# Moving 48 of 160 conditioning chunks from the first block into the second, with three panel places instead of six

## The edit

Of the 160 chunks 112 are made in the first block (`ADA_FIRST`), and 48 after panels of the second block: 26 in the mixer, 10 in the output projection, 12 in the queries. The chunk buffers stay in use, so the second block's panels go through three places: the ring's two and the second place of `CACT`, free once the last chunk of the first block's layers is made. The late chunks write their products over the chunk instead of into `junk`. The second block's conditioning vector is loaded after the first layer's store and activated in the second layer's input projection, and the store of the last gate moves behind the keys.

```diff
--- before.py
+++ after.py
@@ -85,6 +85,8 @@
 ADA = [3 * DC] * DEPTH + [6 * DC]
 ADA0 = [0, 3 * DC, 6 * DC]
 N_ADA = sum(ADA)
+ADA_WITH_LAT = ADA0[2] - 2 * DC
+ADA_FIRST = N_ADA - 2 * DC - 3 * DC
 
 
 COND = 2 * DC
@@ -161,11 +163,12 @@
         first_u = len(plan) - N_EXP // P
         first_2 = next(i for i, p in enumerate(plan) if p[0] == 2)
         ring_at = [RING, RING + PANEL, ADAR, ADAR + PANEL, CACT, CACT + PANEL]
+        SECOND = (0, 1, 5)
         dense_at = [RING, RING + PANEL, AR + 6144, CACT + D]
         cond_at = [CACT, CACT + D, AR + 8192, HL + 3 * D, HL + 7 * D]
         cond_slot = [n % COND_SLOTS for n in range(COND - 4)] + [0, 1, 2, 0]
         cond_before = [[k for k in range(n) if cond_slot[k] == cond_slot[n]] for n in range(COND)]
-        slot_of = [None] * COND + [i % SLOTS if i < first_2 else (i - first_2 + SLOTS) % len(ring_at) for i in range(COND, first_u)]
+        slot_of = [None] * COND + [i % SLOTS if i < first_2 else SECOND[(i - first_2) % len(SECOND)] for i in range(COND, first_u)]
         for j in range(QUAD):
             slot_of[COND + j] = j
         first_1 = next(i for i, p in enumerate(plan) if p[0] == 1)
@@ -439,13 +442,17 @@
                 before, at = at, at + w
                 ada_after[first + j] = round(chunks * at / sum(weights)) - round(chunks * before / sum(weights))
 
-        spread(COND, 46, [0] * 5 + [1.1] * 12 + [1.4] * 18 + [0] * 2)
-        spread(COND + 37, 14, [1] * 6 + [0])
-        spread(COND + 44, 32, [1] * 14 + [0] * 2)
-        for j, n in enumerate([2] * 5 + [1] * 12 + [2] * 4 + [1] * 16):
+        spread(COND, 42, [0] * 5 + [1.2] * 12 + [1.35] * 18 + [0] * 2)
+        spread(COND + 37, 3, [0] * 3 + [1] * 3 + [0])
+        spread(COND + 44, 19, [1] * 14 + [0] * 2)
+        for j, n in enumerate([0] * 3 + [1] * 25 + [0] + [1] * 7 + [0]):
             ada_after[COND + 60 + j] = n
-        spread(COND + 97, 9, [1] * 6 + [0])
-        spread(COND + 104, N_ADA - 2 * DC - 147, [1] * 13 + [0] * 3)
+        spread(COND + 97, 4, [0] * 3 + [1] * 3 + [0])
+        spread(COND + 104, ADA_FIRST - 100, [1] * 13 + [0] * 3)
+        for j, n in enumerate([0] + [1, 1, 0, 1] * 2 + [0, 1, 0, 1] + [0, 1, 0] + [1, 1, 0] * 6 + [1] * 5 + [0] * 3):
+            ada_after[first_2 + j] = n
+        spread(first_2 + 42, 10, [1] * 14 + [0] * 2)
+        spread(first_2 + 58, 12, [0] + [1] * 12 + [0] * 3)
 
         g = COND
         X = region(AR, DC, T2)
@@ -493,6 +500,8 @@
             st = gemm(g, 37, in_proj)
             if layer == 0:
                 begun["next"], st["quad"], st["ahead"] = st, QUAD, 2 * QUAD
+            if layer == 1:
+                st["post"] = "c2"
             g += 37
             stage("load_g", x=G1, chunks=(0, 8), engines=("sp",))
             sl = slice(lo, T2)
@@ -557,9 +566,6 @@
             for i in range(2):
                 stage("load_g", x=G2[i], chunks=(8 + 4 * i, 12 + 4 * i), engines=("sp",))
 
-            if layer == 0:
-                stage("load_c2", engines=("sp",))
-
             def mla_kq(h, q=q, kn=kn, qr=qr, kr=kr):
                 return [(q[:, h, :], kn[h // 4][:, h % 4, :]), (qr[:, h // 2, :], kr_odd if h % 2 else kr)]
 
@@ -579,8 +585,6 @@
                                              for a, b, s in ((0, S, CTX), (S, T2, LAT)) if a >= lo])]
 
             summed = gemm(g, DC, out_proj)
-            if layer == 0:
-                summed["post"] = "c2"
             first = summed["outs"][0]["half"]
             mla["feeds"], summed["after_split"] = summed, 16 * (layer + 1)
             summed["ahead"] = next(i for i in range(HALVES) if (first + i) % HALVES == HALVES - 1)
@@ -589,7 +593,9 @@
             if layer == DEPTH - 1:
                 for o in summed["outs"]:
                     o["gained"] = ("final_g", out_chunk(o["n"] - summed["outs"][0]["n"]))
-            stage("store_x", x=X, gate=layer == DEPTH - 1, engines=("sp",))
+            stage("store_x", x=X, engines=("sp",))
+            if layer == 0:
+                stage("load_c2", engines=("sp",))
 
 
         X = X[:, :, S:T2]
@@ -688,6 +694,7 @@
 
         keys = gemm(g, 1, pkeys)
         keys["choose"], keys["upto"] = 0, queries["k"]
+        stage("store_gate", engines=("sp",))
         g += 1
 
         def dense(p, at):
@@ -830,7 +837,7 @@
                 holder = holder_of[i]
                 if holder is None or holder < COND + QUAD <= first_2 <= i:
                     if i >= first_2:
-                        sp.wait_ge(ada_used, N_ADA - 2 * DC)
+                        sp.wait_ge(ada_used, ADA_WITH_LAT)
                     elif slot_of[i] == SPARE:
                         gr = stages_norm1["groups"][0]
                         sp.wait_ge(x_out, 16 * nout)
@@ -868,11 +875,12 @@
                     begin(sp, "sp", st)
                     sp.dma_start(xstore.rearrange("p (c t) -> p c t", c=DC), st["x"][:, :, S:T2]).then_inc(x_out, 16)
                     nout += 1
-                    if st["gate"]:
-                        a = ADA0[2] + 5 * DC
-                        with nc.allow_non_contiguous_dma(reason="one column of the gates becomes a row"):
-                            sp.dma_start(gate2_d.rearrange("o (c p) -> p (o c)", p=P),
-                                         mod[:, a:a + DC, LAT:LAT + 1].rearrange("p a b -> p (a b)")).then_inc(gate2_out, 16)
+                elif st["kind"] == "store_gate":
+                    sp.wait_ge(ada_used, N_ADA - 2 * DC)
+                    a = ADA0[2] + 5 * DC
+                    with nc.allow_non_contiguous_dma(reason="one column of the gates becomes a row"):
+                        sp.dma_start(gate2_d.rearrange("o (c p) -> p (o c)", p=P),
+                                     mod[:, a:a + DC, LAT:LAT + 1].rearrange("p a b -> p (a b)")).then_inc(gate2_out, 16)
                 elif st["kind"] == "load_gain":
                     begin(sp, "sp", st)
                     for i in range(2):
@@ -914,7 +922,7 @@
                         sp.dma_start(cact[:, i, :], cvec[i:i + 1, :].broadcast_to([P, D])).then_inc(cvec_in, 16)
                 elif st["kind"] == "gemm":
                     gs = [o["g"] for o in st["outs"] if o["g"] is not None]
-                    ahead = len(ring_at) if max(gs, default=0) + 1 >= first_2 else SLOTS
+                    ahead = len(SECOND) if max(gs, default=0) + 1 >= first_2 else SLOTS
                     upto = min(max(gs) + 1 + ahead, first_u + SLOTS) if gs else nxt
                     if st.get("early"):
                         while nxt < len(plan):
@@ -1662,7 +1670,7 @@
                     act.wait_ge(cvec_in, 32)
                     act.activation(cact, cact, ACT.Silu).then_inc(cvec_ready, 1)
                     act.preload_act_table_set("natural_log_exp_and_others")
-                if st.get("post") == "c2" and p_ == 1:
+                if st.get("post") == "c2" and p_ == 2:
                     act.wait_ge(c2_in, 16)
                     act.activation(cact[:, 0, :], cact[:, 0, :], ACT.Silu).then_inc(cvec_ready, 1)
                     act.preload_act_table_set("natural_log_exp_and_others")
@@ -2163,7 +2171,7 @@
 
             both = a < ADA0[1] + 2 * DC
             for v_, m in ((0, CTX), (1, LAT)) if both else ((1 if a < ADA0[2] else 0, LAT),):
-                chain(dve.tensor_tensor_reduce(junk[:, :], w, cact[:, v_, :], 1.0, 0.0, ALU.mult, ALU.add,
+                chain(dve.tensor_tensor_reduce(junk[:, :] if n < ADA_FIRST else w, w, cact[:, v_, :], 1.0, 0.0, ALU.mult, ALU.add,
                                                mod[:, a, m:m + 1]))
             ns = slice(0, 2) if both else slice(1, 2)
             dve.tensor_scalar(mod[:, a, ns], mod[:, a, ns], bada[:, a:a + 1], None, ALU.add).then_inc(ada_used, 1)
@@ -2569,6 +2577,8 @@
                 recurrence(p_ - gates_done - 2)
                 if p_ >= LY0 + 1:
                     dve_gated(dve, p_ - LY0 - 1)
+                for j in range(o["ada"]):
+                    ada_chunk(dve, o["ada0"] + j, chain)
                 if p_ == LY0 + 6:
                     scaled, _ = dve_scaled2(dve, 0, chain)
                     for c in range(8):
```

## The program it belongs to

```python
# first block, for each of two layers
shift, scale, gate = jnp.split(sc @ w_ada[l] + b_ada[l], 3, axis=-1)
shift_c, scale_c, gate_c = jnp.split(sc_ctx @ w_ada[l] + b_ada[l], 3, axis=-1)
h_lat = rms_norm(x, norm_g[l]) * (1.0 + scale[:, None]) + shift[:, None]
h_ctx = rms_norm(xc, norm_g[l]) * (1.0 + scale_c) + shift_c
...
x = x + gate[:, None] * merge_groups(o_a, lat_a[3], o_b, lat_b[3], w_out[l])
...
# second block
mod = sc @ w_ada[l] + b_ada[l]
sh1, sc1, ga1, sh2, sc2, ga2 = jnp.split(mod, N_ADA, axis=-1)
h = _rmsnorm(x, g_mix[l]) * (1.0 + sc1[:, None, :]) + sh1[:, None, :]
mix = _hybrid_mixer(h, w_in[l], ...)
x = x + ga1[:, None, :] * mix
h = _rmsnorm(x, g_ffn[l]) * (1.0 + sc2[:, None, :]) + sh2[:, None, :]
x = x + ga2[:, None, :] * _peer(h, peer_w_q[l], peer_k1[l], peer_k2[l], peer_u[l], peer_v[l])
```

## Baseline

| | |
|---|---|
| time, median of three runs | 3216.02 us (3206.22 to 3217.96) |
| the profiled execution | 3216.67 us, its span 3214.9 us |
| TensorE busy | 2915.2 us (91%) |
| VectorE busy | 2459.4 us (77%) |
| ScalarE busy | 1230.5 us (38%) |
| DMA, mean | 291 GB/s |

### Its profile

How to read it: one execution, slowest core, us unless ns; L and a number is a source line. 1 busy time by engine, 2 the same in 40 slices (tenths; PEclk the granted TensorE clock), 3 DMA queues, 4 the chain that set the end, 5 groups by cost and what they waited for, 6 DMA issues and landing times.

```text
span 3214.9 us, 39706 instructions
## 1 busy us (share of the span) xinstructions
PE 2915.2 (91%) x15118; PEld 2329.1 (72%) x15118; DVE 2459.4 (77%) x3409; ACT 1230.5 (38%) x1885; POOL 714.9 (22%) x744
## 2 busy tenths in 40 slices
PE   7999999899999998999999999999999996756663
PEld 3677787777879997798999999888888885222221
DVE  2489996757878887588644655898989996988886
ACT  3332224444244345445535454444444442111111
POOL 0001100001310100051000000222222225777773
PEclk9999999999999999999999999999999998888877
DMA  9655673536859794377444544999999999999997
GB/s 392 262 209 195 253 287 128 197 118 249 314 217 339 285 369 170 150 283 268 155 148 145 184 171 159 415 413 416 403 417 405 414 396 367 390 409 409 409 410 311
DMA packets 164173, 934.87 MB, mean 291 GB/s; under 512 B 23824, under 2 KB 44560, under 8 KB 56720
## 3 DMA queue, kind: packets, MB, share of 16 engines
q0 software_dynamic: 75264, 503.46, 39.9%
q1 hardware_dynamic: 74896, 405.80, 32.4%
q10 hardware_dynamic: 13824, 23.07, 1.9%
HBM read 902.89 MB, written 29.37 MB: 290 GB/s over the span
## 4 chain that ended last, share of the span: by engine, by line
PE 65%; DVE 16%; DMA 8%; issue 4%; POOL 4%; ACT 2%; DVEq 0%; ACTq 0%; POOLq 0%; SPq 0%
PE psum L1310 32%; PE psum L1209 17%; DMA memh<-dots,memr 4%; DVE psum L2690 3%; DVE w_lo L1632 3%; PE psum L1507 3%; DVE junk L2166 2%; PE psum L1526 2%; PE psum L1260 2%; POOL memr L1077 2%; POOL memh L1065 1%; PE psum L1274 1%; DMA memr<-in_peer_v_dram,memr 1%; PE psum L1241 1%; PE psum L1448 1%
## 5 line engine op out<-in xcount | busy, mean ns | idle before, releaser
L1632 DVE TENSOR_TENSOR w_lo<-memr,w_hi 128x1024 fp32r<-128x1024 f32 x642 | 782.0, 1242 | 309.6 <-ACT w_hi L1625 309.0
L1625 ACT ACTIVATE w_hi<-memr 128x1024 fp32r<-128x1024 f32 x642 | 671.8, 1057 | 869.6 <-PE psum L1310 331.1
L1310 PE MATMUL psum<-h_hi,w_hi 128*128 128x512 f32 (+1 forms) x1600 | 558.0, 349 | 7.7 <-DVE w_lo L1632 7.2
L1310 PE MATMUL psum<-h_hi,w_lo 128*128 128x512 f32 (+1 forms) x1600 | 547.9, 342 | 0.0
L1310 PE MATMUL psum<-h_lo,w_hi 128*128 128x512 f32 (+1 forms) x1600 | 547.8, 342 | 0.0
L2166 DVE CUSTOM_DVE_ANT_0 junk<-memr 128x2048 bf16<-128x2048 f32 x208 | 486.9, 2341 | 38.0 <-DMA memr<-in_ada_dram 36.0
L1209 PE MATMUL psum<-w_hi,l_hi 128*128 128x512 f32 x1024 | 399.1, 390 | 3.9 <-DVE w_lo L1632 3.1
L1209 PE MATMUL psum<-w_hi,l_lo 128*128 128x512 f32 x1024 | 398.4, 389 | 0.0
L1209 PE MATMUL psum<-w_lo,l_hi 128*128 128x512 f32 x1024 | 398.4, 389 | 0.0
L1553 PE MATMUL psum<-memr,memh 128*128 128x512 f32 x448 | 246.0, 708 | 147.0 <-ACT memh L2085 118.3
L1044 POOL DMA_DIRECT2D memr<-in_ada_dram x160 | 86.6, 542 | 1188.8 <-DVE mod L2169 1060.6
(11 more groups left out here) (335 smaller groups left out, 4684.2 us busy)
## 6 DMA issues: line engine op xcount, KB each, us to landing
memr<-in_panels_dram SPq DMA_DIRECT2D x341, 1024.0 KB, 7.5
memr<-in_ada_dram POOLq DMA_DIRECT2D x160, 1024.0 KB, 5.2
dots<-sq ACTq DMA_DIRECT2D x64, 256.0 KB, 9.8
memh<-in_panels_dram SPq DMA_DIRECT2D x10, 1024.0 KB, 13.5
memr<-in_xin_dram SPq DMA_DIRECT2D x4, 1024.0 KB, 8.6
memr<-in_panels_dram SPq DMA_DIRECT2D x8, 512.0 KB, 16.1
gstore<-sq ACTq DMA_DIRECT2D x16, 256.0 KB, 2.8
memh<-gstore SPq DMA_DIRECT2D x2, 2048.0 KB, 8.0
```

The costliest lines, as they stand in the source:

```text
L1310: ins = pe.matmul(bank(o["bank"])[:, 0:o["w"]], w_[:, c, :], x_[:, kc, :], start=kc == 0 and j == 0, stop=kc == DC - 1 and j == 2)
L1625: act.activation(hi, a, ACT.Copy).then_inc(hi_ready, 1)
L1632: dve.tensor_tensor(lo_, a, hi.bitcast(F32), ALU.subtract).then_inc(lo_ready, 1)
```

## On the chip

The kernel needs nearly the same time, 0.14% more.

The changed kernel takes 3218.42 us (median of 20 runs, 3214.77 to 3230.12) against 3214.4 us of the kernel before in the same runs (20, 3206.22 to 3221.86). The ratio is 1.0014, 95% interval 1.0008 to 1.0020: slower by 4 to 5 us. The profiled execution has a span of 3218.5 us, against 3214.9.

What follows compares the result with a forecast made beforehand. The prediction took TensorE to bound the first block nearly everywhere, so moving sums pays only where it stands still. 18 us gained less 6 us charged in the second block gave 12 us: 3204 us, range 3180 to 3228.

Steps and rivals of the forecast that it cites:

- The likeliest class: Whole kernel: time within 0.5% of the kernel before, chance 0.48; faster by over 0.5% had 0.37, slower 0.15.
- the range: Whole kernel: predicted time between 3180 and 3228 us, around 3204 us.
- The gain in the first block: First block's projections: fewer sums there end TensorE waits, 18 us gained.
- its twin: Second layer's up projection, 1200 to 1280 us, TensorE idle 11.6 us: spread falls from 9 to 4, 4 us gained.
- The step that failed: Second block: VectorE busy 40.97 of 80 us, so 112 us of sums fit over some 500 us; 6 us charged.
- Gate store: Store of single elements moves to the saturated start of the expert stage; part of the 6 us charged.
- Three places suffice for the panels: Second block: three places should do, as the stretch from 1120 us streams through two buffers and a spare without idling TensorE.
- The strongest rival of the forecast: Second block: three places too few beside sums, 0.5 us longer per panel over 74 panels, near 3240 us; no separate chance.
- Transfers: Second block: each moved sum keeps its 1 MB transfer; transfers take 0.40 of their share there, so they fit.

## Afterwards

### Why the prediction was wrong

The main cause of the outcome: the first 13 of the 48 sums that were moved into the second block stand in VectorE's order beside that block's convolutions, gates, scans and first attention heads, where TensorE soon waits for what VectorE does next. With only these 13 made short (64 of 2048 columns summed) the kernel took 3203.85 us, ratio 0.9956 (0.9939 to 0.9973), where the whole change had 1.0014. They alone cost 18.6 us, some 6 either way, and with what the rest of the second block lost, the first block's gain is gone.

- **Forecast and outcome.** Forecast were 12 us gained, 3204 us. Measured were 4 to 5 us lost, 3218.42 us, ratio 1.0014 (1.0008 to 1.0020). The likeliest class, within 0.5%, and the range held; the direction did not. That the time lies in the range at all is luck: the gain was put 10 us too low and the cost some 26 us too low, and the two cancel in part.
- **The gain in the first block: right in kind, undersized.** It was put at 18 us: 7 in the first layer's up projection, 4 in its twin in the second layer, 7 in the in and out projections. By the chains of the two traces it is 28.2 us at the end of the first block. The lead grows by 8.4 us from the end of the first input projection to the start of the first output projection, and by 12.0 us around the twin (from 16.2 to 28.2 us); the first input projection gave 5.5 us, and the first output and second input projection 2.3 us together. The twin was put low, by the count of its chunks (9 before, 4 after); its stretch had TensorE idle 11.6 us at a granted clock of 0.91, and after the change 2.6 us at 1.00.
- **The step that failed: room read from the wrong stretch.** The prediction took VectorE's 40.97 busy of 80 us between 1600 and 1680 us, a stretch of attention heads, for the whole second block, and charged 6 us for 48 sums and the gate's store together. The late sums' time on VectorE alone measured 22.5 us (with all 48 short: 3200.99 us, 0.9944), 18.6 of them in the first 13. The trace of the kernel before has these rows for the convolutions and for the stretch from the gate matmuls to the third head (us, then busy PE, PEld, DVE, ACT, POOL, granted clock, DMA share, GB/s):

```profile
1497.05:1540.27 43.22, 43.22 (x363) 43.22 (x362) 35.94 (x60) 20.22 (x30) 0.00 (x0) 1.00 0.58 211
...
1544.60:1628.80 84.20, 83.65 (x633) 78.68 (x634) 49.50 (x75) 47.90 (x74) 0.00 (x0) 1.00 0.45 163
```

- **What the sums met.** Beside the convolutions VectorE was busy 35.94 of 43.22 us already. Per panel it has 4.16 us of its own and TensorE needs 5.76: room for 1.60 us, and a sum with its bias takes 2.45. So a panel with a sum came every 6.61 us, with VectorE alone in the chain, and 0.85 us of each such sum did not fit; TensorE then waited 8.6 us for the last convolution. By the two traces the six sums there cost 8.2 us. From the gate matmuls to the third head VectorE had time left on the average (49.50 of 84.20 us busy), and the other seven sums cost as much, 8.7 us: there a sum stands whole before a split and before the attention's division, for which TensorE waits (8.7 us in eight waits from 1480 to 1770 us, against 0.7 before), and two panels behind such waits took 7.24 and 7.42 us instead of 5.76.
- **What does not make up the 18.6 us.** The gate matmuls took 9.46 instead of 7.17 us in the changed kernel, and its chain waits 6.61 us for a panel at 1512 us. With the 13 sums short both are still there (9.84 us, and a wait of 9.31 us), and so they are with the transfers alone short (9.16 and 4.79 us); with all late sums and transfers short neither is. Either of the two beside three places keeps them up, and how is open.
- **That VectorE keeps its order** is what lets a sum in the middle hold up the split behind it; in the chain after, the split behind each of the six sums starts when the bias that ends the sum has ended. The Trainium skill says in "TensorE: Matmul & The Clock Gate", section "Architectural detail: the array is 16× 32×32, not 1× 128×128", that VectorE's queue is a strict first-in-first-out one; the trace agrees (sum and bias end at 1504.26 us, the split starts at 1504.26 us).
- **Three places suffice for the panels: nearly right.** The strongest rival of the forecast was that three places are too few, at 37 us. The ring of three places alone, without late sums, gave 1.0010 (1.0000 to 1.0021), 3 us. A part of that has a place that the prediction did not have: at the queries' start the panels queue behind the gain loads on SyncE, and TensorE waits for one (a transfer of 6.99 us in the chain). No run had the late sums with more than three places, so what the ring costs beside the sums is not shown.
- **Transfers: not charged.** Cutting the late transfers to a sixteenth gave 3217.76 us, ratio 0.9999 (0.9989 to 1.0009), about 5 us less than the whole change; the two intervals touch. One place for them is the queries, where the changed kernel's chain passes through two late chunks' transfers (7.82 and 10.84 us) with a sum behind each.
- **Gate store: no cost seen.** The first expert transfer in the chain takes 11.22 us after and 11.11 us before.

The terms: 28.2 us gained; 22.5 us for VectorE's part in the late sums, about 5 for their transfers (from 0.9944 to 0.9929 with both short), and 28 - 23 = 5 us that stay lost with both short, of which the ring alone showed 3. That is 4 us lost, and 4 to 5 were measured; since the last term is what was left over, the sum closes by its making and proves no term. What makes up that last term is open.

### What to carry to other kernels

Background work moved to an engine with idle time should be placed by what that engine has left within each step of the pacing engine there, and by what the pacing engine waits for next, not by a busy share over the phase: 2.45 us into a room of 1.60 lost time on every panel that carried a sum, seven sums before gates and divisions cost 8.7 us although VectorE was busy only 49.50 of 84.20 us there, and the 35 sums behind cost 4 us together. Here 25 of the 28.2 us won were lost again within 300 us, where the moved work stood in the way. And when a ring of buffers gets shorter, look in the issuing queue for a load that waits on something else: here the shorter ring was felt there, by some 1 us.

### What was not expected of the hardware

A sum in the chain can be nearly free: of 2.20 us that stood between two splits of a head, 0.49 us reached the head's length (21.99 against 21.50 us). TensorE is busy 21.46 of these 21.99 us, so it has other matmuls to do while the sum runs. Writing the products over the chunk in float32 instead of into a bfloat16 scratch cost nothing: a late sum takes 2283 ns and one into the scratch 2286 ns, both at the median of the changed kernel's trace (the scratch's mean of 2324 ns holds some longer ones, up to 3385 ns). The Trainium skill gives 2291 ns in "VectorE: DVE Perf Modes", section "The TRN2 errata — SBUF-src ops pay a fixed extra latency per instruction", for an addition of two float32 tensors of 2048 elements; here the product of the recurrence's input gate, of that shape, takes 2.28 us in the trace, and so does the sum.
